# Bidirectional encoder trunk on 8 cores: output norm, key norms, key transposes and value taps of the DeltaNet heads placed elsewhere

**Profiler page.** How to read it: one execution, slowest core, us unless ns; L and a number is a source line. 1 busy time by engine, 2 the same in 40 slices (tenths; PEclk the granted TensorE clock), 3 DMA queues, 4 the chain that set the end, 5 groups by cost and what they waited for, 6 DMA issues and landing times. The chain is left out here.

```text
span 1468.5 us, 19174 instructions; the slowest of 8 cores (1456.2 to 1468.5 us)
## 1 busy us (share of the span) xinstructions
PE 1277.5 (87%) x7127; PEld 1093.0 (74%) x7127; DVE 839.8 (57%) x1724; ACT 604.7 (41%) x1445; POOL 251.6 (17%) x156
## 2 busy tenths in 40 slices
PE   3999999999999999993978778888888889897866
PEld 1778888888888888883856667777777778786755
DVE  5432256225522553236577687768696868687723
ACT  4344333433334334342243453535454536354422
POOL 1311112111211121103243221011111010101103
PEclk9999999999999999996979889989898989898778
DMA  7502210122102201213222231212121212121002
GB/s 204 89 30 58 59 44 29 46 57 58 44 29 64 69 29 29 59 45 114 65 72 49 58 76 33 54 33 69 33 69 33 69 33 57 45 54 41 11 29 86
DMA packets 75139, 81.77 MB, mean 56 GB/s; under 512 B 30848, under 2 KB 59656, under 8 KB 74792
## 3 DMA queue, kind: packets, MB, share of 16 engines
q1 hardware_dynamic: 75048, 80.55, 20.8%
HBM read 70.31 MB, written 10.22 MB: 55 GB/s over the span
## 5 line engine op out<-in xcount | busy, mean ns | idle before, releaser
L554 PE MATMUL bank<-h_hi,w_hi 128*128 128x512 f32 x672 | 275.6, 410 | 5.5 <-POOL w_lo L2095 5.5
L554 PE MATMUL bank<-h_hi,w_lo 128*128 128x512 f32 x672 | 265.4, 395 | 0.0
L554 PE MATMUL bank<-h_lo,w_hi 128*128 128x512 f32 x672 | 264.2, 393 | 0.0
L2095 POOL TENSOR_TENSOR w_lo<-w_raw,w_hi 128x1024 fp32r<-128x1024 f32 (+1 forms) x64 | 149.7, 2342 | 617.4 <-ACT w_hi L1730 617.4
L1167 DVE SCALAR_TENSOR_TENSOR arena<-bank,arena 128x384 f32<-128x384 f32 (+2 forms) x96 | 51.7, 538 | 250.7 <-PE bank L625 250.5
L554 PEld LDWEIGHTS bank<-h_hi,w_hi 128*128 128x128 f32 x672 | 128.0, 190 | 29.4 <-issue 6.2
L554 PEld LDWEIGHTS bank<-h_hi,w_lo 128*128 128x128 f32 x672 | 127.3, 189 | 28.0
L554 PEld LDWEIGHTS bank<-h_lo,w_hi 128*128 128x128 f32 x672 | 128.0, 190 | 23.0
L1730 ACT ACTIVATE w_hi<-w_raw 128x1024 fp32r<-128x1024 f32 (+1 forms) x88 | 90.0, 1025 | 71.8 <-PE bank L554 43.4
L1767 ACT ACTIVATE arena<-bank 128x512 f32<-128x512 f32 (+1 forms) x96 | 50.4, 524 | 147.8 <-PE bank L637 147.4
L582 PE MATMUL bank<-h_hi,w_hi 128*128 128x512 f32 x240 | 102.8, 428 | 6.2 <-ACT arena L1863 3.8
(11 more groups left out here) (240 smaller groups left out, 2472.3 us busy)
## 6 DMA issues: line engine op xcount, KB each, us to landing
w_raw<-d_wA SPq DMA_DIRECT2D x40, 512.0 KB, 3.9
w_raw<-d_wB SPq DMA_DIRECT2D x40, 512.0 KB, 3.8
arena<-d_xT SPq DMA_DIRECT2D x16, 512.0 KB, 8.0
arena<-gate_rows SPq DMA_DIRECT2D x24, 256.0 KB, 4.5
arena<-xch SPq DMA_DIRECT2D x8, 528.0 KB, 4.2
xch<-arena SPq DMA_DIRECT2D x4, 528.0 KB, 5.9
xch<-arena SPq DMA_DIRECT2D x8, 264.0 KB, 4.6
arena<-bias_copies SPq DMA_DIRECT2D x16, 128.0 KB, 7.5
```

Of the source, the lines that this page charges most:

```text
L554: mm = pe.matmul(ps_proj[n][:, :], wt, ht, start=(r == 0), stop=(r == per - 1))
L2095: pool.tensor_tensor(w_lo[:, b, 0:n], w_raw[:, b, 0:n], w_hi[:, b, 0:n].bitcast(F32), ALU.subtract).then_inc(w_lo_done, 1)
```

**Timings so far.**

| what | value |
|---|---|
| time, median of 3 | 1469.4 us |
| profiled execution, its own time | 1470.76 us |
| its span on the slowest core | 1468.5 us |
| TensorE busy | 1277.5 us (87%) |
| VectorE busy | 839.8 us (57%) |
| ScalarE busy | 604.7 us (41%) |
| mean granted TensorE clock, die 0 and die 1 | 0.934 and 0.937 |
| one head, from one output sum to the next (1008.48 to 1083.79 us) | 75.3 us |

**Computes.**

```python
qkv = jax.nn.silu(centred_conv(proj[..., :3 * DN_WIDTH], conv_w))   # 5 taps
q = l2_normalize(qkv[..., :DN_WIDTH].reshape(shp)) * (DN_HEAD_DIM ** -0.5)
k = l2_normalize(qkv[..., DN_WIDTH:2 * DN_WIDTH].reshape(shp))
v = qkv[..., 2 * DN_WIDTH:].reshape(shp)
...
o = o_fwd + o_bwd                       # the chunked recurrence, both directions
o = o * lax.rsqrt(jnp.mean(o * o, axis=-1, keepdims=True) + EPS) * out_norm_w
o = o.reshape(B, S, DN_WIDTH) * jax.nn.silu(z)
return o @ w_out
```

**Patch.** The reciprocal root and scaling of the outputs (`output_rms`, `finish`) and their gating (`gate_outputs`) move from the next head's merging to the end of their own head, and the outputs are turned after the front's products. The norms of the keys came from 8 squares with accumulation over the turned keys on ScalarE; now ScalarE squares all keys in one operation (`square_keys`) and TensorE sums them over the partitions by 8 products with a column of ones (`sum_key_squares`). The keys are turned, and copied to `nat_k`, in steps 1 and 3 of the recurrence instead of the merging; the products of keys no longer wait for that and use other banks. The values' five taps, of which four stood in the merging, are all in steps 0 and 1 of the recurrence. A split of weights on VectorE moves behind the first eviction of the merging, and one on ScalarE behind the group evictions.

```diff
@@ -98,6 +98,7 @@
 Q_SUMS_AT = 5
+KEYS_AT = (1, 3)
 HEAD_CHAINS = 6
@@ -357,6 +359,18 @@
         o_bank = psum[3]
+        def key_sums(h):
+            return psum[1 if h else 5][:, 0:NC]
+        def kk_bank(h, half):
+            return psum[2 + half if h else 6 + half]
+        def turned_bank(h, half):
+            return psum[2 if h else half]
         const_loaded = sem("const_loaded")
@@ -801,23 +817,38 @@
             def turn_keys(h, half):
-                pe.wait_ge(silu_done, h * 3 + 1)
-                pe.wait_ge(proj_evicted[half], B0 + 3 * (h + 1) + EV_FREE)
-                if half == 0 and h > 1:
-                    pe.wait_ge(gated, h - 1 + HEAD_FREE)
+                if h == 0:
+                    pe.wait_ge(silu_done, 1)
+                    pe.wait_ge(proj_evicted[half], B0 + 3 + EV_FREE)
+                elif half == 0:
+                    pe.wait_ge(low_done, h * 2 + 2)
+                else:
+                    pe.wait_ge(nat_out, h * 2 + 1)
                 for c in range(4):
                     t = (4 * half + c) * P
-                    mm = pe.transpose(psum[half][:, c * P:(c + 1) * P], keys_t(h)[:, t:t + P], ident[:, :])
+                    mm = pe.transpose(turned_bank(h, half)[:, c * P:(c + 1) * P], keys_t(h)[:, t:t + P], ident[:, :])
                 mm.then_inc(nat_turned, 1)
             def key_products(h, half):
                 kT = kT2[:, h % 2, :, :]
-                pe.wait_ge(nat_out, h * 2 + (half + 1))
+                pe.wait_ge(silu_done, h * 3 + 1)
+                if h:
+                    pe.wait_ge(carry_out, h * UNIT_GROUPS)
                 for c in range(4 * half, 4 * half + 4):
-                    mm = pe.matmul(psum[half if h else 6 + half][:, (c % 4) * P:(c % 4 + 1) * P], kT[:, c, :], kT[:, c, :],
+                    mm = pe.matmul(kk_bank(h, half)[:, (c % 4) * P:(c % 4 + 1) * P], kT[:, c, :], kT[:, c, :],
                                    start=True, stop=True)
                 mm.then_inc(kk_done, 1)
+            def sum_key_squares(h):
+                pe.wait_ge(k_squared, h + 1)
+                if h:
+                    pe.wait_ge(proj_evicted[1], B0 + 3 * (h + 1) + EV_FREE)
+                for c in range(NC):
+                    mm = pe.matmul(key_sums(h)[:, c:c + 1], k_sq[:, c * P:(c + 1) * P], ones[:, 0:1],
+                                   start=True, stop=True)
+                mm.then_inc(k_summed, 1)
             def rest_of_front(h, fill):
@@ -833,6 +864,7 @@
                 pe.wait_ge(q_out, h * 2 + 2)
+                pe.wait_ge(nat_out, h * 2 + 2)
                 for c in range(IN_CH):
@@ -851,10 +883,9 @@
             def turn_outputs(h):
-                pe.wait_ge(proj_evicted[0], B0 + 3 * (min(h + 2, DH - 1) + 1) + EV_FREE)
                 pe.wait_ge(oscaled, h + 1)
                 for c in range(OWN_CH):
-                    mm = pe.transpose(psum[0 if h + 1 < DH else 5][:, c * P:(c + 1) * P], o_own[:, c, :], ident[:, :])
+                    mm = pe.transpose(o_bank[:, c * P:(c + 1) * P], o_own[:, c, :], ident[:, :])
                 mm.then_inc(oh_turned, 1)
@@ -885,7 +916,7 @@
                 def carry(g):
...
                     if h and g == 1:
-                        pe.wait_ge(osq_step, (h - 1) * O_STEPS + 1)
+                        pe.wait_ge(gated, h + HEAD_FREE)
                     if g > 1:
@@ -939,21 +970,17 @@
                         carry(g + 2)
-                    if h and g == 1:
-                        turn_outputs(h - 1)
+                for g in range(2):
+                    second_rows(g)
                 if more:
-                    turn_keys(h + 1, 0)
-                second_rows(0)
-                if more:
-                    turn_keys(h + 1, 1)
-                second_rows(1)
+                    for half in range(2):
+                        key_products(h + 1, half)
                 for g in range(UNIT_GROUPS):
                     last_rows(g)
+                    if more and g == 0:
+                        sum_key_squares(h + 1)
                     if g + 2 < UNIT_GROUPS:
                         second_rows(g + 2)
-                    if more and g == 1:
-                        for half in range(2):
-                            key_products(h + 1, half)
                 pe.wait_ge(fin_out, G0 + UNIT_GROUPS)
@@ -1002,16 +1029,19 @@
                             pe.wait_ge(vn_out[d], h * IN_CH + (i if d == FWD else i - OUT_CH) + 1)
+                            if more and i == 0:
+                                pe.wait_ge(low_done, h * 2 + 4)
                             pe.matmul(o_bank[:, own * P:(own + 1) * P], qkt[:, unit_of(c, d), :], v_new[:, d, :],
...
                         sum_squares(h + 1)
+                    if more and i in KEYS_AT:
+                        turn_keys(h + 1, KEYS_AT.index(i))
                     fill(i, 2)
...
                     end_of_front(h + 1, more > 1)
-                else:
-                    turn_outputs(h)
+                turn_outputs(h)
             def layer_b():
@@ -1023,10 +1053,13 @@
                 project_head(0, 84, 60)
-                for step in (turn_keys, key_products):
-                    for half in range(2):
-                        step(0, half)
+                for half in range(2):
+                    key_products(0, half)
+                sum_key_squares(0)
+                for half in range(2):
+                    turn_keys(0, half)
                 sum_squares(0)
+                pe.wait_ge(nat_out, 2)
                 project_head(1, 0, 120)
@@ -1409,8 +1442,8 @@
             def token_factors(h):
...
                 T = h * TOKEN_STEPS
-                dve.wait_ge(nat_out, h * 2 + 2)
-                dve.tensor_scalar(t[:, NORM, :], t[:, NORM, :], EPS, None, ALU.add).then_inc(token_step, 1)
+                dve.wait_ge(k_summed, h + 1)
+                dve.tensor_scalar(t[:, NORM, :], key_sums(h), EPS, None, ALU.add).then_inc(token_step, 1)
                 dve.wait_ge(token_step, T + 1)
@@ -1498,19 +1531,15 @@
                     add_rows(g, first_made, 4, first_out)
-                    if g == 0:
-                        if h:
-                            finish(h - 1)
-                        if h and more:
-                            convolve(h + 1, 1)
-                    if g == 1 and h:
-                        gate_outputs(h - 1)
+                    if g == 0 and h and more:
+                        split(B0 + 4 * (h + 2), 0)
+                if h and more:
+                    convolve(h + 1, 1)
+                    split(B0 + 4 * (h + 2) + 1, 1)
                 for g in range(2):
                     add_rows(g, second_made, 6, second_out)
-                if h and more:
-                    split(B0 + 4 * (h + 2) + 1, 1)
                 if more:
-                    convolve(h + 1, 2, 0, 2)
+                    token_factors(h + 1)
                 for g in range(UNIT_GROUPS):
@@ -1528,10 +1557,6 @@
                         add_rows(2, second_made, 6, second_out)
-                    if more and g == 0:
-                        convolve(h + 1, 2, 2, 2)
-                    elif more and g == 1:
-                        token_factors(h + 1)
                 if more:
@@ -1540,8 +1565,10 @@
                 def background(i, part):
...
                         return
-                    if i == 0 and part:
-                        convolve(h + 1, 2, 4, 1)
+                    if (i, part) == (0, 1):
+                        convolve(h + 1, 2, 0, 3)
+                    if (i, part) == (1, 0):
+                        convolve(h + 1, 2, 3, 2)
                     if more > 1:
@@ -1583,12 +1610,12 @@
                     rest_of_front(h + 1)
+                finish(h)
                 if more > 1:
-                    convolve(h + 2, 0)
-                    split(B0 + 4 * (h + 3), 0)
-                if not more:
-                    finish(h)
-                    gate_outputs(h)
+                    convolve(h + 2, 0, 0, 2)
+                gate_outputs(h)
+                if more > 1:
+                    convolve(h + 2, 0, 2, 3)
             def sum_outputs(h):
@@ -1878,13 +1905,15 @@
                         act.wait_ge(ds_made[d], moves(h - 1, d))
-                act.activation(nat_k[:, h % 2, 4 * half:4 * half + 4, :], psum[half].rearrange("p (c t) -> p c t", c=4),
-                               ACT.Copy)
-                for c in range(4):
-                    n = 4 * half + c
-                    mv = act.activation(o_dir[:, half, c, :], psum[half][:, c * P:(c + 1) * P], ACT.Square,
-                                        accum_out=tokens(h)[:, NORM, n:n + 1])
-                mv.then_inc(nat_out, 1)
+                act.activation(nat_k[:, h % 2, 4 * half:4 * half + 4, :],
+                               turned_bank(h, half).rearrange("p (c t) -> p c t", c=4), ACT.Copy).then_inc(nat_out, 1)
+            def square_keys(h):
+                act.wait_ge(silu_done, h * 3 + 1)
```

(27 more changed lines are left out.)

**Predicted.** VectorE was taken to set the pace in the merging, TensorE in the recurrence. A gain of 5.6 us less 2.2 us gave 3.4 us a head, 22 us off 1469.4 us: 1448 us, range 1434 to 1463 us.

**Effect.** Change in run time: -0.54%.

The changed kernel takes 1460.8 us against 1469.4 us, the medians of 11 runs each; the ratio is 0.9946, with a 95% interval of 0.9928 to 0.9963. That is faster by 0.54%, or about 8 of the 22 us that were forecast. In some executions of either kernel a whole die shows a lower clock and the time is longer (up to 1587.9 us with the change); the ratios and mean spans leave these out. The time lies inside the range of 1434 to 1463 us, near its upper end.

A forecast was written before the change was run, and what follows sets the result against it.

The forecast's parts named there:

- VectorE paces the merging, and four taps of 4.63 us leave it.: Merging: VectorE, busy 21.69 of 25.3 us, sets the pace; removing four value taps takes 4.63 us off it.
- VectorE's waits in the merging fall from 3.3 to 2.3 us, so that with the taps the merging becomes 5.6 us shorter.: Merging: most of two waits for TensorE's second products go, a key-sum wait comes; with the taps, about 5.6 us saved.
- The wait for the key sums: Merging, VectorE before the final additions: a new wait for silu, squares and eight products with ones, estimated at about 2 us.
- Key turns cost 0.9 us of TensorE.: Recurrence, TensorE: eight key turns, at 0.45 us for four products, add 0.9 us a head.
- Of 5.9 us of taps 1.0 us is exposed.: Recurrence, VectorE's first two steps: five value taps take about 5.9 us; TensorE's fill products leave 1.0 us exposed.
- 0.3 us for two more evictions on ScalarE.: Recurrence, ScalarE: two more evictions were counted as costing 0.3 us a head.

**Why the predicted gain was too large.**

The main cause of the small gain is shown: of 4.3 us that the front and merging of a head lost, the recurrence took 3.1 us back, and 1.8 us of these come from one place in ScalarE's order, for which the prediction had put 0.3 us. With that one eviction moved behind silu, step 4 of the recurrence went from 7.46 us back to 5.68 us (5.64 us before the change), and the mean span of the cores from 1454.1 to 1444.2 us, against 1462.8 us before the change. With the second half of the key turns in step 5 instead of step 3 it was the same: step 4 at 5.64 us and 1443.4 us.

- **VectorE paces the merging, and four taps of 4.63 us leave it.** Right for the kernel before: VectorE had 4.8 us less to do from the output sum to the end of the merging, as a mean over all cores. With the taps put back alone the kernel was at 1.0036 of the time before, so without their move there was no gain at all. But in the changed kernel they weigh less there than their length: put back, they made the merging 1.9 us longer, as two of them fit into a wait.
- **VectorE's waits in the merging fall from 3.3 to 2.3 us, so that with the taps the merging becomes 5.6 us shorter.** Missed. The two old waits went, as said, but 3.54 us of new ones came on the slowest core, and over all cores VectorE waited 4.1 us in a merging where it had waited 3.4 us. The wait for the key sums was sized rightly (forecast about 2 us, 2.47 us on that core, 2.4 us in the mean). What the sum left out is TensorE's own chain around it: the eight products with ones are 16 instructions of one column each and still take 1.98 us, nearly as much as the 2.05 us of the 16 instructions of the key products with 128 columns, and the loads of their weights take 2.00 us. They stand between the last products of the first and second group. With two taps put into VectorE's wait for them (0.42 us of wait left) the merging kept its 30.4 us, and with the key factors moved behind the second final addition the wait showed up ahead of the next addition instead (1.93 us) and the merging stayed at 30.7 us; so it was not VectorE that set its end any more. That the key sums are the part of TensorE's row that matters is argued from their length, not shown by a run without them. The granted clock fell more often near the end of the merging (0.91 in the last 9 us before the masked key products, 0.98 before the change), but it explains little: in the 26 of 40 heads where it stayed full the stage took 30.2 us. Measured: -4.3 us, 1.3 us less than forecast.
- **Key turns cost 0.9 us of TensorE.** Right: 0.4 us in each of two steps, where 0.45 us for four products had been counted.
- **Of 5.9 us of taps 1.0 us is exposed.** Near the measured size, in part by luck. The five taps took 6.8 us, since the first one took 1.68 us in all 40 heads, not 0.75 us. What they cost depends on the clock: with two taps less in the first steps step 2 began 1.0 us earlier in the mean, 1.7 us earlier where the clock was full, and no earlier where it was under 0.8. The granted clock in the first 7.7 us of the recurrence rose from 0.78 to 0.87 in the mean over all cores (2.4 GHz is 1.00, 1.2 GHz is 0.5), but the taps then set the pace, and this gain of clock stayed largely unused. Until step 2 begins the recurrence is 0.9 us longer, where 1.0 us for taps and 0.45 us for a turn were counted.
- **"0.3 us for two more evictions on ScalarE."** This is the step that failed most. I priced the evictions by part of their length, 0.6 us, with no row behind the figure, and not by what they wait for and who stands behind them. The second one stands ahead of silu and its table load, waits 1.67 us for a turn that TensorE does late in the step, and delays the rounding of weights, the split on VectorE, the state update and with it TensorE's step 4. It cost 1.8 to 1.9 us in each of six heads and 0.7 us in the seventh, together 11.8 us; taking it away brought 9.9 us in the mean over all cores, and 12.4 us on the cores whose clock was 0.95 or more. The kernel's time was then 0.9898 of the time before, a gain of 15 us instead of 8.

The Trainium skill's page "PSUM — Partial Sum Buffer", section "Engine vs sequencer instructions", says that the queues of ScalarE and VectorE are strict first in, first out. The trace agrees: silu's inputs had been there since the last tap ended at 1040.75 us, and it still stood behind the 1.67 us wait and began at 1055.17 us. The Trainium skill's page "ScalarE: Activation LUTs", section "What ACT_TABLE_LOAD costs", gives 1283 ns for the load of a table and about 1380 ns more for a drain at each switch. The load was 1.28 us here; a drain is not to be seen, since silu followed 0.02 us behind the load and the load right behind the eviction, so this switch cost 1.28 us.

The sum as measured: -4.3 + 0.9 + 0.4 + 1.8 = -1.2 us a head, or 8.4 us in seven heads, against -3.4 us and 22 us forecast. Of the 2.2 us a head that are missing, 1.3 us are new waits in the merging and 0.9 us the recurrence: 1.5 us more for the eviction (1.8 against 0.3), and 0.6 us less until step 2 begins. What stays open is why single pairs of cores had a lower clock in some executions of the faster kernels; with it the slowest core hides some of what the stages gain. With the second key turn in step 5, for instance, cores 6 and 7 had a clock of 0.81 and 0.80 from 800 to 1000 us, and the six others 0.93 to 0.96.

**What to carry to other kernels.**

Before an operation is moved into a dependent loop, look at the engine's order at its new place: what it waits for there, and which long chain (table load, activation, rounding, split) stands behind it. An eviction of 0.6 us cost 1.8 us by its place and next to nothing behind that chain. Where work or a wait is removed from the engine that sets the pace, walk through the other engine's order once more, as it may set the pace next.

**What the runs showed of the hardware.**

Sums over partitions by products with a column of ones, with the data as weights, cost a weight load each: 16 instructions of 128x1 took 1.98 us (1.84 us in the mean of the 29 heads where the clock stayed full meanwhile), 16 of 128x128 2.05 us. Here are they both, in the merging of the changed kernel, and the weight loads of the former.

```profile
1019.53 2.05 PE L839 MATMUL bank<-arena 128*128 128x128 f32 x16 [0.64 <-ACT arena L1895]
...
1022.99 1.98 PE L849 MATMUL bank<-ones,arena 128*128 128x1 f32 x16
```

```profile
1022.88 2.00 PEld L849 LDWEIGHTS bank<-ones,arena 128*128 128x128 f32 x16
```

The first of the five taps, at the start of the recurrence, took 1.68 us in all 40 heads looked at, and the same operation took 0.75 us in the merging of the kernel before. GpSimd fills a tile with zeros over part of it; whether that is the cause no run shows.

```profile
1033.14 1.39 POOL L2153 MEMSET arena<- 128x1536 f32 x1 [15.52 <-DVE arena L1478]
1033.39 1.68 DVE L1421 TENSOR_SCALAR arena<-arena,conv_w 128x1024 f32<-128x1024 f32 x1
```

The granted clock, which changes between 1.2 and 2.4 GHz, was lower at the start of the recurrence with four taps more in the merging: in the first 7.7 us it was 0.69 in the mean over all cores and five heads, and 0.87 without them. The length of the merging alone does not tell it, as the kernel before had 0.78 with the longest merging of the three (34.8 us, against 32.4 and 30.5 us). A slower clock also hid VectorE's taps: at the full clock two of them delayed step 2 by 1.7 us, and at a mean clock under 0.8 by nothing.
